# Loads ordered by contraction index and five jobs of the first pair summed together, in the first phase of a hybrid retention/mLSTM layer on eight cores

## The chip, the cores and the metric

One Trainium2 chip, all eight of its cores, one launch. The metric is the device time in microseconds of the slowest core. The cores share nothing during the run: each holds its own window of tokens and works through the others' tokens for the keys and values it needs. All numbers of instructions below are those of core 5, the slowest core of the profiled execution.

## The reference

One layer, float32 throughout. A modulation vector comes from the conditioning, the normalised input is modulated, one projection gives all queries, keys, values and gates, two bidirectional mixers (retention and mLSTM) run on it, and an output projection and a squared-ReLU MLP follow:

```python
mod = (silu(cond) @ w_ada + b_ada); sh1, sc1, g1, sh2, sc2, g2 = split(mod, 6)
h = rms_norm(x, norm1_g) * (1 + sc1) + sh1
proj = h @ w_in     # rq, rk, rv, rg, mqk, mv, mo, mgate; D = 1024, each block 512 wide
s_new = s * chunk_decay + einsum('bhsd,bhse->bhde', ki * to_end, vi)     # retention state
x = x + g1 * (concat(retention, mlstm) @ w_out)
x = x + g2 * (square(relu(rms_norm(x, norm2_g) * (1 + sc2) + sh2) @ w_ff1) @ w_ff2)
```

## The kernel before

Four phases run one after another, each in a block of its own: `other_tokens`, `own_projection`, `attention`, `output_mlp`. The change is in `other_tokens` (from L158), which takes the first 44% of the span.

`other_tokens` computes, for the tokens of the other cores, the retention keys (rk), retention values (rv), mLSTM keys (mk), mLSTM values (mv) and the mLSTM gates. Tokens come in 14 tiles of 128, in 7 pairs (`PAIRS`), two tiles and their borders (260 columns) in one buffer x. Contraction is over D = 1024, in 8 steps k of 128 (`KT`). Each product of two float32 matrices is three matmuls (`product`, L101: low times high, high times low, high times high), so both operands are split: ScalarE rounds a tile (high), and VectorE or GpSimd subtracts it from the raw tile (low).

A pair is 13 jobs (`JOBS`, L174), each summed over all k into one of five PSUM banks in turn: gate; rk, rv, mv for each of the two tiles (24 matmuls of 512 columns each); mk for each of four heads (24 matmuls of 260 columns); two transposes T of the finished keys. Between them TensorE does small work written into the same list: `sum_squares(p+1)` behind rk 1 (column sums for the norm of the next pair, once VectorE's `sum_tiles(p+1)` is done), `spread_norms(p+1)` behind rv 1, and `retention_state(2p)` and `(2p+1)` behind mk 1 and mk 3 (keys times weighed values, after VectorE's `rotate` and `weigh_values`). Every engine runs its own list in the written order, so an instruction that waits holds back all behind it on that engine.

Ahead of the first pair, 8 loads of w_ada (1 MB each, 16 rows of the modulation, two to a load), the gate weights and 8 pieces of w_in (1 MB each, a half of rk, rv, mk or mv in k) go in this order through `stage`, three slots of 1 MB (`SLOTS`, L162). SyncE issues them at L330 in order, each once its slot has been used up: a modulation load after its two sums (VectorE L668), a piece after its low part (VectorE L699, or GpSimd L828 for pieces 1, 4 and 7, `BY_POOL`). ScalarE rounds a piece at L444. In the modulation order of w_ada, the gain of any slice of x is known only when all 16 rows are summed, so `modulate(0)` and the first job come after all of that. After the weights, the slots of `stage` serve as the pair's own buffers: slot 0 for raw keys, values and the valid mask, slot 1 for the convolution and keys, slot 2 for rk and its rotation. SyncE's loads behind the pieces are x of pair 1 (L294), then taps, valid mask and row mask.

ScalarE also issues DMAs: four of gate rows in each pair (L458) and two quarters of a modulation row at a time (L404, `load_quarters`), which VectorE sums at L627 (`sum_quarters`) at seven points of a pair.

## Time and profile before

| | us |
|---|---|
| Three timed runs, median (lowest to highest) | 1075.02 (1073.3 to 1078.48) |
| The profiled execution, its own time | 1076.26 |
| Its span on core 5 (cores from 1053.6 to 1074.1) | 1074.1 |
| TensorE matmul busy | 916.7 (85%) |
| VectorE, ScalarE, GpSimd busy | 578.0, 368.6, 110.8 |
| Mean granted TensorE clock, core 5 | 0.904 |

Time runs from the span's start. A line of a timeline gives start, duration, engine and source line, what is written from what, the shape, a count and, in square brackets, how long the engine was idle before it and who released it. Matmuls are pipelined, so the distance of two starts is the cost of one, not its duration. The granted clock is 1.00 at the full level and 0.50 at half of it. PE is TensorE's matmul, PEld its weight load, DVE VectorE, ACT ScalarE, POOL GpSimd; a q behind the name (SPq, ACTq) is the DMA issue by that engine.

### The profile page before, as it was taken

How to read it: one execution, taken by the hardware profiler on the slowest of the kernel's cores; microseconds unless marked ns; L12 is line 12 of the kernel's file. 1: busy time of each engine (PE TensorE's matmuls, PEld its weight loads, DVE VectorE, ACT ScalarE, POOL GpSimd, SP SyncE). 2: the span in 40 equal slices, each digit the busy share in tenths (PEclk: the TensorE clock that was granted, in tenths of full speed). 3: DMA queues.
4: the chain of work that ended last, by engine and by line, in shares of the span. 5: the costliest groups of instructions: out<-in, count | busy, mean ns of one | idle time of the engine just before them, and what ended most of it. 6: DMA issues, size and time to landing. Idle time of an engine off the chain costs nothing. (4 is left out here: it accounts for less than half of the span.)

```text
span 1074.1 us, 13920 instructions; the slowest of 8 cores (1053.6 to 1074.1 us)
## 1 busy us (share of the span) xinstructions
PE 916.7 (85%) x5494; PEld 822.9 (77%) x5494; DVE 578.0 (54%) x1089; ACT 368.6 (34%) x588; POOL 110.8 (10%) x54
## 2 busy tenths in 40 slices
PE   0377899999999999648898866999979899999995
PEld 0265788888888888548887865467759799999995
DVE  3756547465656555846367753342235666774442
ACT  4341524242424242245413211531114455543330
POOL 0032000000000000006533320110000000000000
PEclk9988899999999999958989987695659899999997
DMA  8862323232223241165335634000007277455431
GB/s 246 275 214 74 88 67 85 83 89 81 83 82 97 67 127 43 36 195 189 117 99 157 151 88 134 14 1 0 2 3 277 84 229 257 157 164 163 151 113 45
DMA packets 71920, 124.21 MB, mean 116 GB/s; under 512 B 7984, under 2 KB 49712, under 8 KB 70704
## 3 DMA queue, kind: packets, MB, share of 16 engines
q1 hardware_dynamic: 53520, 102.68, 30.6%
q10 hardware_dynamic: 18336, 20.66, 6.8%
q8 instruction: 43, 0.70, 0.3%
q14 instruction: 21, 0.17, 0.1%
HBM read 113.03 MB, written 10.15 MB: 115 GB/s over the span
## 5 line engine op out<-in xcount | busy, mean ns | idle before, releaser
L107 PE MATMUL oth_acc<-oth_w,oth_hT 128*128 128x512 f32 x336 | 135.5, 403 | 2.5 <-DVE oth_w L699 2.4
L108 PE MATMUL oth_acc<-oth_w,oth_hT 128*128 128x512 f32 x336 | 132.9, 396 | 0.0
L109 PE MATMUL oth_acc<-oth_w,oth_hT 128*128 128x512 f32 x336 | 132.8, 395 | 0.0
L107 PE MATMUL mlp_acc<-mlp_yT,mlp_w 128*128 128x294 f32 x320 | 98.9, 309 | 7.1 <-DVE mlp_yT L2029 4.8
L109 PE MATMUL mlp_acc<-mlp_yT,mlp_w 128*128 128x294 f32 x320 | 97.1, 304 | 0.0
L108 PE MATMUL mlp_acc<-mlp_yT,mlp_w 128*128 128x294 f32 x320 | 97.0, 303 | 0.0
L1275 POOL TENSOR_TENSOR own_w<-own_raw,own_w 128x2048 fp32r<-128x2048 f32 x15 | 68.7, 4583 | 87.4 <-ACT own_w L1013 87.4
L107 PE MATMUL mlp_acc<-mlp_fT,mlp_w 128*128 128x294 f32 x256 | 77.0, 301 | 0.0
L107 PEld LDWEIGHTS oth_acc<-oth_w,oth_hT 128*128 128x128 f32 x336 | 64.0, 191 | 16.7 <-DVE oth_w L699 2.6
L108 PE MATMUL mlp_acc<-mlp_fT,mlp_w 128*128 128x294 f32 x256 | 76.3, 298 | 0.0
L109 PE MATMUL mlp_acc<-mlp_fT,mlp_w 128*128 128x294 f32 x256 | 76.1, 297 | 0.0
L109 PEld LDWEIGHTS oth_acc<-oth_w,oth_hT 128*128 128x128 f32 x336 | 63.5, 189 | 15.0
L108 PEld LDWEIGHTS oth_acc<-oth_w,oth_hT 128*128 128x128 f32 x336 | 63.9, 190 | 13.4
L107 PE MATMUL oth_acc<-oth_hT,oth_w 128*128 128x260 f32 x224 | 65.1, 290 | 4.8 <-POOL oth_w L828 4.8
L107 PEld LDWEIGHTS mlp_acc<-mlp_yT,mlp_w 128*128 128x128 f32 x320 | 61.9, 193 | 8.4 <-DVE mlp_w L1989 4.9
L1989 DVE TENSOR_TENSOR mlp_w<-first_raw,mlp_w 128x1024 fp32r<-128x1024 f32 x36 | 44.1, 1224 | 39.8 <-ACT mlp_w L1895 39.6
L109 PE MATMUL oth_acc<-oth_hT,oth_w 128*128 128x260 f32 x224 | 64.3, 287 | 0.0
L108 PE MATMUL oth_acc<-oth_hT,oth_w 128*128 128x260 f32 x224 | 64.3, 287 | 0.0
L1989 DVE TENSOR_TENSOR mlp_w<-mlp_raw,mlp_w 128x1024 fp32r<-128x1024 f32 x36 | 44.1, 1224 | 36.0 <-ACT mlp_w L1895 34.1
L107 PE MATMUL own_acc<-own_hT,own_w 128*128 128x296 f32 x192 | 63.2, 329 | 0.0
L108 PEld LDWEIGHTS mlp_acc<-mlp_yT,mlp_w 128*128 128x128 f32 x320 | 62.1, 194 | 0.0
L109 PEld LDWEIGHTS mlp_acc<-mlp_yT,mlp_w 128*128 128x128 f32 x320 | 62.0, 194 | 0.0
(301 smaller groups left out, 2110.5 us busy)
## 6 DMA issues: line engine op xcount, KB each, us to landing
own_raw<-in_w_in SPq DMA_DIRECT2D x16, 1024.0 KB, 6.4
first_raw<-in_w_ff SPq DMA_DIRECT2D x32, 512.0 KB, 4.1
mlp_raw<-in_w_ff SPq DMA_DIRECT2D x32, 512.0 KB, 4.0
oth_ada<-in_w_ada ACTq DMA_DIRECT2D x96, 128.0 KB, 2.3
oth_stage<-in_w_ada SPq DMA_DIRECT2D x8, 1024.0 KB, 9.9
oth_stage<-in_w_in SPq DMA_DIRECT2D x8, 1024.0 KB, 7.1
x<-in_x_other SPq DMA_DIRECT2D x7, 1040.0 KB, 8.3
mlp_ada<-in_w_ada SPq DMA_DIRECT2D x8, 512.0 KB, 5.4
```

The source lines that it names most:

```text
L107: pe.matmul(acc, left(1, k), right(0, k), start=(first and k == 0), stop=False)
L108: pe.matmul(acc, left(0, k), right(1, k), start=False, stop=False)
L109: last = pe.matmul(acc, left(0, k), right(0, k), start=False, stop=(final and k == n - 1))
L1275: pool.tensor_tensor(w[:, j, 1, :, :], raw[:, n % 2, :, :], w[:, j, 0, :, :].bitcast(F32), ALU.subtract).then_inc(w_lo, 1)
L1989: dve.tensor_tensor(w[:, n % RING, 1, :, :], raw_of(n), w[:, n % RING, 0, :, :].bitcast(F32), ALU.subtract).then_inc(w_lo, 1)
```

## The change

1. The modulation loads are ordered by k: each brings row k of the shift and row k of the scale, so that after two loads the gain of two k is known. The first four pieces of w_in bring two k each of both rk and rv, the last four are as before. `LOADS` is the new order; SyncE goes through it and each load waits until its slot's last content is used up. The first four pieces all use slot 0. x of pair 0 is loaded first, right behind cond.
2. TensorE sums gate, rk 0, rv 0, rk 1 and rv 1 of pair 0 together (`stream`), two k at a time into five banks, as the low parts of piece and h of these k arrive.
3. The order of jobs in every pair is now gate, rk 0, rv 0, rk 1, rv 1, the four mk, mv, T. `retention_state(2p)` comes behind rv 1, `(2p+1)` behind mk 1. `sum_squares(p+1)` is still behind rk 1.
4. VectorE's and ScalarE's orders follow: x of pair 0 is squared and normalised between modulation sums; all low parts of weights are VectorE's; pieces 4 and 5 are rounded ahead of pair 0's gate copy and split behind `weigh_values(0)`, pieces 6 and 7 behind `normalise(1)`; keys 0 and 1 are taken later in each pair, and in the last pair the scan of the gates comes ahead of `rotate(1)`.

No arithmetic is added or removed. The diff, without the declarations and helpers that only rename (`loaded`, `split_weights` on ScalarE and VectorE, `finish_modulation` for two k in place of all, `split_chunk`, and waits for `w_lo` in place of `split_of`):

```diff
-    JOBS = ["gate", ("rk", 0), ("rv", 0), ("mk", 0), ("mk", 1), ("rk", 1), ("rv", 1), ("mk", 2), ("mk", 3),
+    JOBS = ["gate", ("rk", 0), ("rv", 0), ("rk", 1), ("rv", 1), ("mk", 0), ("mk", 1), ("mk", 2), ("mk", 3),
             ("mv", 0), ("mv", 1), ("T", 0), ("T", 1)]
-    BY_POOL = range(1, PIECES, 3)
+    STREAMED = JOBS[0:5]
+    LOADS = [("ada", 0), ("gate", 0), ("ada", 1), ("piece", 0), ("ada", 2), ("ada", 3), ("piece", 1), ("ada", 4), ("ada", 5),
+             ("piece", 2), ("ada", 6), ("ada", 7), ("piece", 3), ("piece", 4), ("piece", 5), ("piece", 6), ("piece", 7)]
+    SLOT = [n % 3 for n in range(13)] + [1, 0, 1, 0]
+    PIECES = 8
...
+        def consumed(load):
+            kind, i = load
+            if kind == "ada":
+                return ada_sum, 2 * (i + 1)
+            return (wg_lo, 1) if kind == "gate" else (w_lo, i + 1)
...
+            if i < CHUNKS:
+                k = slice(i * CK, (i + 1) * CK)
+                return (raw_.rearrange("p (b k n) -> p b k n", b=2, k=CK), w[:, 0:2, 0, k, :], w[:, 0:2, 1, k, :])
...
+            load_x(0)
+            for n, load in enumerate(LOADS):
+                kind, i = load
+                if SLOT[n] in SLOT[:n]:
+                    sp.wait_ge(*consumed(LOADS[max(e for e in range(n) if SLOT[e] == SLOT[n])]))
...
+                elif i < CHUNKS:
+                    src = a["w_in"][RK:RV + 1, :, i * CK:(i + 1) * CK, :].rearrange("b p k n -> p b (k n)")
+                    dst = dst.rearrange("p (b n) -> p b n", b=2)
...
-                if n == SLOTS - 1:
-                    load_x(0)
+                if load == ("piece", 2):
                     sp.dma_start(rope[:, :, :, :], a["rope_other"][0]).then_inc(rope_loaded, 16)
-                if n == ADA:
                     sp.dma_start(state[:, :, :, :], a["st_ret"]).then_inc(s_loaded, 16)
...
             def modulate(g, after=lambda c: None):
                 act.wait_ge(xn_ready, g + 1)
-                act.wait_ge(gain_step, 4)
                 for k in range(KT):
+                    if k % CK == 0:
+                        if g == 0:
+                            split_weights(k // CK)
+                        act.wait_ge(gain_step, 2 * (k // CK + 1) if g == 0 else 2 * CHUNKS)
                     last = act.activation(x[:, k, columns(g)], x[:, k, columns(g)], ACT.Identity, scale=keep["gain1"][:, k:k + 1],
...
+            act.wait_ge(cond_ready, 1)
+            square(0)
...
+            act.wait_ge(*loaded(("gate", 0)))
+            act.activation(wg[:, 0, :], stage[:, SLOT[LOADS.index(("gate", 0))], 0:KT * NG + P - NG], ACT.Copy).then_inc(wg_hi, 1)
+            modulate(0, lambda c: round_chunk(0, c))
             act.wait_ge(lg_dve, 2)
...
+            split_weights(4)
+            split_weights(5)
...
                     if p == 0 and t == 0:
-                        act.wait_ge(*split_of(PIECES - 3))
+                        act.wait_ge(ada_sum, 2 * KT)
                     act.wait_ge(turned, 2 * p + t)
                     act.wait_ge(k_stored, 16 * 2 * p)
                     act.activation(rkpre, src, ACT.Copy, scale=KSCALE).then_inc(act_read, 1)
                     if t == 0:
                         square(p + 1)
                         load_quarters(POINTS * p + 1)
+                    if t == 1 and p == 0:
+                        split_weights(6)
+                        split_weights(7)
+                    if t == 0:
                         if p:
                             soften(p)
...
+            def stream():
+
+                for k in range(KT):
+                    if k % CK == 0:
+                        pe.wait_ge(h_lo, k // CK + 1)
+                        pe.wait_ge(w_lo, k // CK + 1)
+                    ends = {"first": (k == 0), "final": (k == KT - 1)}
+                    for q, job in enumerate(STREAMED):
+                        bank = acc[:, q, :]
+                        if job == "gate":
+                            last = product(pe, bank[:, 0:PW], 1, lambda c, _: wg[:, c, k * NG:k * NG + P],
+                                           lambda c, _: hT[:, c, k, :], **ends)
+                        else:
+                            cols = slice(job[1] * TH + 1, job[1] * TH + 1 + P)
+                            last = product(pe, bank, 1, lambda c, _: hT[:, c, k, cols],
+                                           lambda c, _: w[:, BLOCK_OF[job[0]], c, k, :], **ends)
+                        if k == KT - 1:
+                            last.then_inc(done, 1)
...
-                    last.then_inc(done, 1)
+                    if p or job not in STREAMED:
+                        last.then_inc(done, 1)
                     if job == ("rk", 1):
                         sum_squares(p + 1)
                     if job == ("rv", 1):
                         spread_norms(p + 1)
+                        retention_state(2 * p)
                     if job == ("mk", 1):
-                        retention_state(2 * p)
-                    if job == ("mk", 3):
                         retention_state(2 * p + 1)
...
+            def sum_modulation(k):
+                dve.wait_ge(*loaded(("ada", k)))
+                for c in range(2):
+                    dst = stage[:, SLOT[LOADS.index(("ada", k))], c * D:(c + 1) * D]
+                    dve.scalar_tensor_tensor(out=dst, in0=dst, scalar=1.0, in1=cond[:, :], op0=ALU.mult, op1=ALU.mult,
+                                             accum_out=mods[:, c * KT + k:c * KT + k + 1]).then_inc(ada_sum, 1)
...
+            sum_modulation(0)
+            sum_tiles(0)
+            dve.wait_ge(lg_act, 3)
+            dve.tensor_scalar(keep["lg"][:, :], logit[:, :], 0.0, None, ALU.min).then_inc(lg_dve, 1)
+            dve.wait_ge(lg_dve, 1)
+            dve.tensor_tensor(keep["lg"][:, :], keep["lg"][:, :], lgabs[:, :], ALU.subtract).then_inc(lg_dve, 1)
+            average(0)
+            sum_modulation(1)
+            normalise(0)
+            for c in range(CHUNKS):
+                if c:
+                    sum_modulation(2 * c)
+                    sum_modulation(2 * c + 1)
+                finish_modulation(c)
+                split_weights(c)
+                split_chunk(0, c)
...
                 rotate(0)
                 weigh_values(0)
+                if p == 0:
+                    split_weights(4)
+                    split_weights(5)
                 sum_quarters(POINTS * p)
-                dve.wait_ge(k_ready, p)
-                take_keys(0)
-                take_keys(1)
                 if p == 0:
                     dve.wait_ge(s_loaded, 16)
                     dve.wait_ge(cdec_ready, 8)
...
                     dve.wait_ge(scaled, 2 * HEADS)
                 sum_tiles(p + 1)
                 sum_quarters(POINTS * p + 1)
-                add_state(2 * p)
                 average(p + 1)
                 sum_quarters(POINTS * p + 2)
                 if p:
                     gate_rows(p)
+                if p == PAIRS - 1:
+                    scan_gates()
                 rotate(1)
                 weigh_values(1)
+                add_state(2 * p)
+                normalise(p + 1)
+                if p == 0:
+                    split_weights(6)
+                    split_weights(7)
+                dve.wait_ge(k_ready, p)
+                take_keys(0)
+                take_keys(1)
                 sum_quarters(POINTS * p + 3)
-                normalise(p + 1)
                 take_keys(2)
                 take_keys(3)
+                add_state(2 * p + 1)
                 sum_quarters(POINTS * p + 4)
                 if p == PAIRS - 1:
                     sum_tiles(GROUPS - 1)
-                    scan_gates()
...
             root(0)
             pool.wait_ge(wg_hi, 1)
-            pool.tensor_tensor(wg[:, 1, :], stage[:, ADA % SLOTS, 0:KT * NG + P - NG], wg[:, 0, :].bitcast(F32), ALU.subtract
-                               ).then_inc(wg_lo, 1)
-            for i in BY_POOL:
-                src, hi, lo = piece_memory(i)
-                pool.wait_ge(w_hi, i + 1)
-                pool.tensor_tensor(lo, src, hi.bitcast(F32), ALU.subtract).then_inc(w_lo[1], 1)
+            pool.tensor_tensor(wg[:, 1, :], stage[:, SLOT[LOADS.index(("gate", 0))], 0:KT * NG + P - NG], wg[:, 0, :].bitcast(F32),
+                               ALU.subtract).then_inc(wg_lo, 1)
```

## Rows read from the trace of the kernel before

**Rows 1.** Busy time in stretches: stretch, length, per engine; then clock, DMA share, GB/s.
```profile
20.00:30.00 10.00, 0.00 (x0) 0.00 (x0) 6.04 (x7) 2.14 (x2) 0.00 (x0) 1.00 1.00 324
80.00:90.00 10.00, 3.03 (x25) 2.82 (x24) 2.15 (x7) 3.82 (x4) 4.66 (x1) 0.84 0.44 140
300.00:350.00 50.00, 49.31 (x290) 43.23 (x290) 29.92 (x73) 17.61 (x27) 0.85 (x1) 1.00 0.26 75
```

**Rows 2.** Timeline of TensorE, pair 0 and the start of pair 1.
```profile
48.34 0.56 PE L107 MATMUL oth_acc<-oth_hT,wg 128*128 128x260 f32 x1 [12.32 <-DVE oth_hT L611]
...
90.79 2.04 PE L523 MATMUL oth_st<-oth_vw,oth_stage 128*128 128x128 f32 x8 [7.75 <-DVE oth_vw L711]
...
99.16 0.83 PE L507 MATMUL oth_norm<-ones,oth_ssum 128*128 128x1 f32 x6 [0.27 <-DVE oth_ssum L595]
...
129.04 0.56 PE L107 MATMUL oth_acc<-oth_hT,wg 128*128 128x260 f32 x1 [4.09 <-DVE oth_hT L611]
```

**Rows 3.** Timeline of TensorE, a steady pair: gate, rk 0, mk 0, the next gate.
```profile
236.94 0.36 PE L107 MATMUL oth_acc<-oth_hT,wg 128*128 128x260 f32 x1 [0.68 <-DVE oth_hT L611]
...
239.91 0.40 PE L107 MATMUL oth_acc<-oth_w,oth_hT 128*128 128x512 f32 x1
...
251.04 0.28 PE L107 MATMUL oth_acc<-oth_hT,oth_w 128*128 128x260 f32 x1
...
289.64 0.36 PE L107 MATMUL oth_acc<-oth_hT,wg 128*128 128x260 f32 x1 [0.68 <-DVE oth_hT L611]
```

**Rows 4.** Timeline of VectorE, the same pair: values weighed, tiles summed.
```profile
251.24 0.69 DVE L711 TENSOR_TENSOR oth_vw<-oth_acc,oth_wdec 128x512 f32<-128x512 f32 x1 [2.71 <-PE oth_acc L109]
...
257.33 1.96 DVE L592 TENSOR_REDUCE oth_ssum<-oth_sq 128x260 f32<-128x1040 f32 x1
260.44 1.96 DVE L592 TENSOR_REDUCE oth_norm<-oth_sq 128x260 f32<-128x1040 f32 x1 [1.14 <-ACT oth_sq L376]
262.43 0.42 DVE L595 TENSOR_TENSOR oth_ssum<-oth_ssum,oth_norm 128x260 f32<-128x260 f32 x1
```

**Rows 5.** Timeline of the start: norms spread, x normalised.
```profile
34.58 1.45 PE L77 MATMUL oth_norm<-ident,oth_mean 128*128 128x128 f32 x6 [2.60 <-POOL oth_mean L818]
...
37.17 2.31 DVE L604 TENSOR_TENSOR x<-x,oth_norm 128x2080 f32<-128x2080 f32 x1
```

**Rows 6.** Instructions on the slots, to 92 us: duration ns min/median/max, first and last start, form.
```profile
L668 DVE SCALAR_TENSOR_TENSOR oth_stage<-oth_stage,oth_cond x16: 1212/1219/1704, 10.2 to 43.4; 128x1024 f32<-128x1024 f32 x16
...
L444 ACT ACTIVATE oth_w<-oth_stage x8: 1890/1912/1920, 52.3 to 80.3; 128x2048 fp32r<-128x2048 f32 x8
...
L699 DVE TENSOR_TENSOR oth_w<-oth_stage,oth_w x5: 2291/2293/5336, 54.3 to 76.6; 128x2048 fp32r<-128x2048 f32 x5
```

**Rows 7.** DMA issues around 32, 57, 75 and (two) 87 and 120 us: KB, us to landing.
```profile
oth_stage<-in_w_ada SPq DMA_DIRECT2D x1, 1024.0 KB, 6.6
...
oth_stage<-in_w_in SPq DMA_DIRECT2D x1, 1024.0 KB, 5.2
...
x<-in_x_other SPq DMA_DIRECT2D x1, 1040.0 KB, 8.3
...
oth_stage<-in_valid_other SPq DMA_DIRECT2D x2, 130.0 KB, 3.1
```

**Rows 8.** Timelines of ScalarE (gate, rk 0) and VectorE (quarters ahead of softening), pair 0.
```profile
82.15 0.45 ACT L453 ACTIVATE oth_ssum<-oth_acc,oth_gbias 16x256 f32<-16x256 f32 x1
...
87.19 0.60 ACT L467 ACTIVATE oth_stage<-oth_acc 128x512 f32<-128x512 f32 x1 [4.59 <-issue]
...
121.99 0.08 DVE L627 DVE_READ_ACCUMULATOR oth_ada<-oth_ada,oth_cond 128x1 f32 x1
```

**Rows 9.** Timeline of VectorE, last pair: the scan of the gates and the last average.
```profile
440.25 7.80 DVE L648 TENSOR_TENSOR_SCAN grows<-grows,oth_zero 32x1792 f32<-32x1792 f32 x2
...
458.23 0.15 DVE L599 TENSOR_SCALAR oth_mean<-oth_norm 128x3 f32<-128x3 f32 x1
```

**Rows 10.** Timeline of TensorE in the next phase: eight small products behind two waits.
```profile
574.35 1.13 PE L1123 MATMUL own_st<-own_vw,x 128*128 128x129 f32 x8 [1.45 <-issue]
...
585.23 2.02 PE L1123 MATMUL own_st<-own_vw,x 128*128 128x129 f32 x8 [2.29 <-DVE sml L1246]
```

More of the change, by code:

```diff
@@ L482, in _ @@
                 src = take(("mv", 0))
+                if p == 0:
+                    act.wait_ge(w_lo, PIECES)
                 act.wait_ge(v_stored, 16 * 2 * p)
@@ L542, in parts @@
                             if p == 0 and job[1] == 0:
-                                pe.wait_ge(*split_of(2 * BLOCK_OF[job[0]] + half_))
+                                pe.wait_ge(w_lo, 2 * BLOCK_OF[job[0]] + half_ + 1)
                             yield half_ * KT // 2, half_ == 0, half_ == 1
-                    if job == "gate":
+                    if p == 0 and job == "gate":
+                        stream()
+                    if p == 0 and job in STREAMED:
+                        pass
+                    elif job == "gate":
                         for k in range(KT):
@@ new lines, in finish_modulation @@
+            def finish_modulation(c):
+                k = slice(c * CK, (c + 1) * CK)
+                both = [v[:, 0:2 * KT].rearrange("p (j k) -> p j k", j=2)[:, :, k] for v in (keep["mod"], mods, b_ada)]
+                dve.wait_ge(ada_sum, 2 * (c + 1) * CK)
+                dve.tensor_tensor(both[0], both[1], both[2], ALU.add).then_inc(gain_step, 1)
+                dve.wait_ge(gain_step, 2 * c + 1)
+                dve.scalar_tensor_tensor(out=keep["gain1"][:, k], in0=both[0][:, 1, :], scalar=1.0, in1=norm1[:, k],
+                                         op0=ALU.add, op1=ALU.mult).then_inc(gain_step, 1)
```

99 lines of the change are left out of this document (30 added, 69 removed).

## The prediction, made before the changed kernel had run

> **What bounds the kernel now.** I read the stages first [rows 1]. In a steady pair TensorE is busy 49.3 of 50 us at the full clock: such a pair costs its matmuls and nothing else. In pair 0 it is busy 3.0 of 10 us around 85 us. The timeline of TensorE there [rows 2] gives the first job at 48.34, a wait of 7.75 us before the retention products of 90.79, the sums of squares of pair 1 at 99.16 and the first job of pair 1 at 129.04. Two steady pairs start at 236.94 and 289.64 [rows 3], so a pair takes 52.7 us, and pair 0, from 48.34 to 129.04, takes 80.7. What can be won is therefore in pair 0 (28 us, and some of the 48 before it); what can be lost is there too, and in any steady pair in which the new order makes TensorE wait, because nothing hides a wait there.
>
> The sum below is for core 5, the slowest, whose profiled execution took 1076.26 us (span 1074.1); the three timed runs have a median of 1075.02.
>
> **Part 1, the start.** x now goes ahead of the first modulation load and its squares right behind cond. At saturation a core moves 324 GB/s [rows 1], so a 1 MB load costs 3.2 us of queue: the first sums on VectorE move from 10.2 to some 12.5 (10.2 to 13.4). Then in the new VectorE order: two sums of 1.15 us in cadence (2.3; a row with 1.22 overlaps its successor), sum of tiles 5.5 (as 257.33 to 262.85, [rows 4]), at 20.3; the logarithms behind the squares on ScalarE end near 21.2; average near 22.1; sums of load 1 to 24.5, with the power and the spreading (1.45 at the low clock [rows 5]) beside them and up to 25.6; normalising 2.31 [rows 5], 27.9. ScalarE rounds piece 0 (1.91), VectorE splits it (2.29 [rows 6]) and its slice of h (0.65): TensorE's stream starts at 32.9, 15.4 us before the old first job.
>
> **Part 2, the turns.** Piece c uses slot 0, which is free only when VectorE has split piece c-1. So each further chunk costs landing + ScalarE 1.91 + VectorE 2.29 + 0.15 of hand-overs. Landing alone: 5.2 us for a w_in load, 6.6 for a modulation load [rows 7]; the new pieces have the short rows of the latter and the source of the former, so I take the middle, 5.9, and a turn of 10.25 (9.55 to 10.95). The modulation sums between (4 of 1.15, 4.6) fit in it. Piece 3 is split at 32.2 + 3 x 10.25 = 63.0 (60.8 to 65.1). TensorE has per chunk two k of 3 matmuls at 0.12 and 12 at 0.23, 6.3 us warm, up to 12.5 cold; it waits between chunks and ends the five jobs at 70 to 72. The old kernel ended rv 0 at 83 and rv 1 after 99.16 + 6, so by this count alone the stream is far ahead. Its matmuls cost the same: rk 0 to rv 0 in the steady pair shows no cost for changing bank.
>
> A rule of the Trainium skill, DMA: Bandwidth & Descriptors, section "Anatomy of one DMA": a fixed part of about 2 us, then bytes over 436 GB/s. By it a lone piece lands in 4.4 us, an estimate, and the three turns would be 4.5 us shorter in all; the lone loads of this trace took 5.2 and 6.6, so the sum goes by those.
>
> **Part 3, what stands behind the stream.** The end of pair 0 isn't set by those five jobs but by the chain to pair 1's sums of squares, for TensorE's order has sum_squares(1) behind rk 1 and spread_norms(1) and retention_state(0) behind rv 1, before any mk. Piece 5 waits for the split of piece 3: 63.0 + 5.2, rounded at 70.2. ScalarE's order has the gate copy behind that rounding; from there to the copy of rk 0 it took 5.04 us (82.15 to 87.19, four row DMAs and two quarter loads issued between [rows 8]): 75.2. Rotating and weighing, from 87.19 to 90.6 before: 78.6. Only then VectorE splits pieces 4 and 5, 4.5 us: 83.1. SyncE issues its loads in order, so piece 7 and, behind it, x of pair 1 wait for the split of piece 5. x is issued at 83.5; before, it was issued at 74.87. It lands 8.3 us later behind one piece [rows 7] and here behind two, 9.2: 92.7. Squares 1.1, sum of tiles 5.5: TensorE can sum at 99.3, where it did at 99.16. But before it had only rv 1, mk 2, mk 3, mv 0, mv 1 and T ahead of it; now all four mk, having idled since 71. Rest: column sums 1.4, average and power 1.4, spreading 1.45, retention 1.7, four mk 11.7, cold start 1.3, retention 0.8, two mv 11.3, T 1.0 = 32.1, end at 131.4 against 125.0.
>
> VectorE is later still. After 99.2: quarters, average and the wait for the next quarter load to 104.3; rotate, weigh, add state, normalise 6.4 to 110.7; splits of 6 and 7, 4.5, to 115.2. The valid mask is issued behind piece 7's split and takes 3.1 [rows 7], so take_keys starts at 118.8; keys, quarters, state 4.2; convolution to keys ready 6.85 from about 123, 130; quarters 131 to 133. From there to the first job of pair 1 it was 7.0 us (122.04 to 129.04, softening, rounding and splitting in a row [rows 8, 2]): 139. Pair 0 ends at 139 where it ended at 129.04: **+10 us**, +5 to +14 with the ends of part 2 (2.1 each way), 2 for the start and 1 to 3 for the quarter loads.
>
> GpSimd loses its three splits (no gain by itself: in the new order VectorE's four of 2.29 lie in the turns above). The sixteen small exponentials of ScalarE now lie after chunk 3 and hide behind the landing of piece 5.
>
> **Part 4, a steady pair.** rk 1 and rv 1 now follow rv 0 at once, but sum_squares(p+1) stays behind rk 1. VectorE can sum the tiles only after weigh_values(0): it reads rv 0 at 251.24, 14.3 us after the pair's start, quarters to 15.7, then 5.5 for the two reductions with a square between [rows 4]: 21.2. TensorE ends rk 1 at 14.1 + 5.55 = 19.65 ([rows 3]: 14.1 for gate, rk 0, rv 0, of which 2.97 is the gate). Before, mk 0, mk 1 and a retention product (6.6 us) lay between. New wait: 1.6 us in each of pairs 1 to 5, **+8.0 us**. Queued behind it: rv 1, the spreading, the retention, all the mk, so nothing catches up. Pair 6 reduces 148 columns, not 260, and is just in time. The rest of the order I followed through the pair with the same rows: rotate(1) waits for the retention product until 29.2, keys are ready at 51.0 where mv 1 ends at 52.6, so T isn't late; margin for ScalarE's rounding about 0.3 us, so up to +0.4 a pair on top.
>
> **Part 5, pair 6.** The scan (7.8 us [rows 9]) moves ahead of rotate(1). Retention 13, now behind mk 1, then waits for weigh_values(1) until 37, where TensorE is at 32.7: 4.4 us, perhaps a cold start. But the scan no longer lies between mk 3 and the average of the last group, which sets the end (458.23, with a wait of 12.25 us on TensorE before it). VectorE from the last keys: state, quarters, sum of tiles, convolution, state, average 14.8 us, ending at 62.9 of the pair where it was 63.2. **-0.4 us**, -3 (clock stays up) to +1.
>
> **Sum**: 10 + 8.0 - 0.4 = +17.6 for core 5, and the other cores run the same program. From the median 1075.0: **1092 us**.
>
> **The rivals.**
> A, faster: the chain of part 3 doesn't hold, since x of pair 1 or piece 5 comes much earlier than I have it. Then mk 0 would start when pieces 4 and 5 are split, at 83, and T would end 83 + 25 + 1 = 109, some 15 us ahead of before; with part 4 that is 1075 - 15 + 8 = 1068. It decides at a landing of x before about 83. For it: the stream is 15 us ahead. Against it: SyncE's order, which leaves x no way past piece 7. The point at which the kernel as a whole breaks even is 18 us earlier keys in pair 0.
> B, the wait of part 4 is hidden (VectorE reads rv 0 earlier, or the reductions overlap): 1092 - 8 = 1084. Against it: 5.5 us is the same in every pair.
> C, the 1.6 us wait lets the clock fall to 1.2 GHz in each pair. Cold stretches of 2.7 to 5.4 us cost half their length: +1.4 to 2.7 in five pairs, 1092 + 10 = 1102. Rows speak both ways: behind a wait of 1.45 eight small products took 1.13, behind 2.29 they took 2.02 [rows 10]; 1.6 is nearer to the first.
> D, gains and losses cancel (pair 0 breaks even and pair 6 gains 3, B too): within 5 us of 1075.
>
> **How the numbers follow.** Forecast 0.62, B 0.12, C 0.12, D 0.06, A 0.08. Forecast alone: 1075 + 5 + 6 - 3 = 1083 to 1075 + 14 + 10 + 1 = 1100. The range takes in C and B's middle: 1081 to 1103. Half a per cent (5.4 us) is about what a measurement can tell from no change: faster 0.08 (A), same 0.06 (D), slower 0.86.
>
> **What the new profile would show.** First stream matmul near 33; piece loads some 10 us apart; TensorE idle from 71 to 99 before the column sums L507; x of pair 1 issued after 80; first gate matmul of pair 1 near 139; 1.6 us idle before L507 in pairs 1 to 5 and a period of 54.3; a wait near 4 us before a retention product in pair 6. I'd be wrong if x of pair 1 were issued before 75, if the period stayed 52.7, or if the stages behind (own projection, attention, MLP), which start later by the same amount, took up the shift.

## The result and the profile after

The changed kernel takes 1106.26 us (median of four runs, 1104.37 to 1110.94) against 1075.14 for the kernel before (four runs, 1073.3 to 1078.48): a ratio of 1.028, 95% interval 1.026 to 1.031. It is slower by 31 us, where 17 were forecast. The profiled execution took 1106.73 us; its slowest core, core 4, has a span of 1105.1, and the rows below are of that core. Some executions of any of these kernels are slower, with a lower granted clock on the cores of one half of the chip; every median and ratio here is of the other executions.

The stretches that answer to [rows 1], by the same view (stretch, length, busy time of TensorE, its weight load, VectorE, ScalarE, GpSimd; granted clock, DMA share, GB/s), and four stretches of the stream:

```profile
80.00:90.00 10.00, 0.00 (x0) 0.00 (x0) 6.39 (x9) 0.60 (x1) 0.00 (x0) 0.63 0.14 35
270.00:310.00 40.00, 38.65 (x228) 33.81 (x227) 25.50 (x60) 13.45 (x19) 0.85 (x1) 1.00 0.10 30
...
23.00:35.00 12.00, 2.56 (x11) 2.42 (x12) 8.29 (x13) 3.65 (x5) 2.67 (x2) 1.00 0.55 124
35.00:47.00 12.00, 7.88 (x31) 6.21 (x30) 7.93 (x13) 3.54 (x4) 0.00 (x0) 0.92 0.95 290
47.00:59.00 12.00, 8.75 (x30) 6.88 (x30) 7.28 (x12) 3.54 (x4) 0.00 (x0) 0.78 0.94 273
59.00:71.00 12.00, 9.39 (x31) 7.36 (x31) 8.46 (x13) 4.94 (x6) 0.00 (x0) 0.73 0.74 247
```

Around 85 us TensorE does nothing at all; in the steady pairs it keeps the full clock in spite of its new wait; and in the middle of the stream the DMA engines are the busiest part, with a share of 0.95 at 290 GB/s and of 0.94 at 273 (0.74 at 247 in the last stretch).

TensorE's timeline after, for [rows 2] and [rows 3]: the four chunks of the stream, the column sums of pair 1, the gate of pair 1, then a steady pair.

```profile
34.65 0.56 PE L107 MATMUL oth_acc<-oth_hT,wg 128*128 128x260 f32 x1 [7.34 <-DVE oth_hT L653]
...
46.91 0.59 PE L107 MATMUL oth_acc<-oth_hT,wg 128*128 128x260 f32 x1 [4.12 <-DVE oth_hT L653]
...
59.53 0.58 PE L107 MATMUL oth_acc<-oth_hT,wg 128*128 128x260 f32 x1 [3.78 <-DVE oth_hT L653]
...
70.91 0.38 PE L107 MATMUL oth_acc<-oth_hT,wg 128*128 128x260 f32 x1 [2.08 <-DVE oth_hT L653]
...
108.29 1.44 PE L526 MATMUL oth_norm<-ones,oth_ssum 128*128 128x1 f32 x6 [29.25 <-DVE oth_ssum L638]
...
147.83 0.56 PE L107 MATMUL oth_acc<-oth_hT,wg 128*128 128x260 f32 x1 [8.00 <-DVE oth_hT L653]
...
205.05 0.36 PE L107 MATMUL oth_acc<-oth_hT,wg 128*128 128x260 f32 x1 [0.69 <-DVE oth_hT L653]
...
226.24 0.83 PE L526 MATMUL oth_norm<-ones,oth_ssum 128*128 128x1 f32 x6 [1.35 <-DVE oth_ssum L638]
...
259.39 0.36 PE L107 MATMUL oth_acc<-oth_hT,wg 128*128 128x260 f32 x1 [0.71 <-DVE oth_hT L653]
```

The first job now starts at 34.65, but TensorE then idles 29.25 us ahead of three tiny column sums (the row counts six), with every key job queued behind them; the first of these could have run from 91 on, when its weights, pieces 4 and 5, were split. The steady pair takes 259.39 - 205.05 = 54.3 us, and 1.35 of it is a wait that [rows 3] doesn't have.

Where the 31 us are is read from one instruction that every pair has: ScalarE's read of the gate job (L453 before, L466 after), and the first rounding of the own phase. The table is worked out from the timelines of ScalarE, as the mean over the eight cores of each profiled execution; its last column is the timed median. The kernel before, timed again beside each group of runs, had medians of 1073.8 to 1077.2, so the ratios below, each against that one, compare better than the last column does.

```
                   gate read 0   0 to 1   1 to 6   6 to own   own to end   median
before                79.8        52.1    263.5      70.5       598.1      1075.1
after                 77.6        73.8    274.0      67.1       600.5      1106.3
order alone           80.8        61.4    275.5      67.3       598.7      1094.1
order, late sums      81.5        51.5    263.8      68.3       596.6      1074.5
scans alone           79.9        52.1    263.5      70.4       597.8      1073.7
after, sums in rv 1   75.7        73.2    263.6      68.2       598.3      1089.7
after, x early        76.0        63.5    274.1      67.6       596.8      1089.4
after, tables later   75.4        73.4    275.7      67.4       597.9      1102.0
after, pieces first   86.9        71.8    276.2      67.9       597.9      1112.3
after, less loaded    73.9        72.2    274.2      67.6       602.3      1099.0
after, all edits      76.2        55.3    263.7      68.8       600.0      1073.8
all edits and two     77.5        52.0    265.3      68.0       598.4      1073.6
softening later       82.2        50.0    260.5      70.4       598.7      1070.1
order and softening   81.6        47.8    263.4      68.3       596.2      1070.3
```

So the change gives -2.2 in the start, +21.7 in pair 0, +10.6 over five pairs, -3.4 in the last, and +2.4 behind it. Not all of this is the change: the last column of stretches runs from 596.2 to 602.3 in kernels whose later phases are the same; the start of those with the old loads from 79.8 to 82.2; and the start of those with an unchanged stream (after, sums in rv 1, x early) from 75.7 to 77.6, with the last chunk of the stream at 69.0 and 68.8 in the mean in the two later kernels and at 70.9 in this one. Differences of some 2 us in the start and the stream tell nothing. In the three kernels with the softening moved (last three rows), ScalarE softens ahead of the read that ends pair 0, so that this read comes later than the job it belongs to; there I go by the first gate matmul of pair 1.

### The profile page after: what moved, and what is told of

Same layout as the page of the kernel before. It is cut to its first block and busy times, and to the rows that moved or that the text cites. A ratio compares the mean times of both kernels' runs of the same rounds, so it can differ in the third digit from the quotient of the medians.

```text
span 1105.1 us, 13928 instructions; the slowest of 8 cores (1081.0 to 1105.1 us)
## 1 busy us (share of the span) xinstructions
PE 931.1 (84%) x5494; PEld 831.3 (75%) x5494; DVE 585.7 (53%) x1098; ACT 367.7 (33%) x588; POOL 96.7 (9%) x51
## 5 line engine op out<-in xcount | busy, mean ns | idle before, releaser
L107 PE MATMUL oth_acc<-oth_w,oth_hT 128*128 128x512 f32 x336 | 136.5, 406 | 0.0
L109 PE MATMUL oth_acc<-oth_w,oth_hT 128*128 128x512 f32 x336 | 136.0, 405 | 0.0
L108 PE MATMUL oth_acc<-oth_w,oth_hT 128*128 128x512 f32 x336 | 136.0, 405 | 0.0
L107 PE MATMUL mlp_acc<-mlp_yT,mlp_w 128*128 128x294 f32 x320 | 99.9, 312 | 7.1 <-DVE mlp_yT L2088 4.8
L108 PE MATMUL mlp_acc<-mlp_yT,mlp_w 128*128 128x294 f32 x320 | 98.1, 306 | 0.0
L109 PE MATMUL mlp_acc<-mlp_yT,mlp_w 128*128 128x294 f32 x320 | 98.0, 306 | 0.0
L109 PEld LDWEIGHTS oth_acc<-oth_w,oth_hT 128*128 128x128 f32 x336 | 65.2, 194 | 15.3
L1334 POOL TENSOR_TENSOR own_w<-own_raw,own_w 128x2048 fp32r<-128x2048 f32 x15 | 68.8, 4594 | 90.2 <-ACT own_w L1072 90.2
L107 PEld LDWEIGHTS oth_acc<-oth_w,oth_hT 128*128 128x128 f32 x336 | 65.6, 195 | 14.2
L108 PEld LDWEIGHTS oth_acc<-oth_w,oth_hT 128*128 128x128 f32 x336 | 65.5, 195 | 14.1
L107 PEld LDWEIGHTS mlp_acc<-mlp_yT,mlp_w 128*128 128x128 f32 x320 | 62.7, 196 | 8.5 <-DVE mlp_w L2048 4.9
L107 PE MATMUL own_acc<-own_hT,own_w 128*128 128x296 f32 x192 | 65.6, 342 | 0.0
L108 PEld LDWEIGHTS mlp_acc<-mlp_yT,mlp_w 128*128 128x128 f32 x320 | 63.1, 197 | 0.0
L398 ACT ACTIVATE x<-x,mod,gain 128x260 f32<-128x260 f32 (+1 forms) x72 | 35.4, 571 | 83.0 <-DVE x L647 83.0
```

Source lines behind the costliest of these rows:

```text
L107: pe.matmul(acc, left(1, k), right(0, k), start=(first and k == 0), stop=False)
L108: pe.matmul(acc, left(0, k), right(1, k), start=False, stop=False)
L109: last = pe.matmul(acc, left(0, k), right(0, k), start=False, stop=(final and k == n - 1))
L398: last = act.activation(x[:, k, columns(g)], x[:, k, columns(g)], ACT.Identity, scale=keep["gain1"][:, k:k + 1], bias=keep["mod"][:, k:k + 1])
L1334: pool.tensor_tensor(w[:, j, 1, :, :], raw[:, n % 2, :, :], w[:, j, 0, :, :].bitcast(F32), ALU.subtract).then_inc(w_lo, 1)
```

## The experiments

**The job order apart from the loads.** Two kernels built on the one before. The first moves the gate scans alone; the second adds the new job order, VectorE's order that goes with it, and nothing of the loads or the stream.

```diff
+                if p == PAIRS - 1:
+                    scan_gates()
                 rotate(1)
...
                     sum_tiles(GROUPS - 1)
-                    scan_gates()
```

> The kernel before, with one line of the change alone: in the last pair the two gate scans stand on VectorE ahead of the second rotation, not behind the sums over the own tokens. Theory (the changed kernel is 3.3 us shorter from the gate read of pair 6 to the first rounding of the own phase, because the scans no longer stand in the chain behind the keys): about 1072, that stretch 67 us against 70.4. Rival (the 3.3 us come from the new job order of that pair): 1075, stretch unchanged.

Measured: ratio 1.000 (0.998 to 1.003), stretch to the own phase 70.4. The theory fell: on core 5 the average of the last group stands 60.0 us behind the gate read of its pair in both kernels. The scans push rotate(1) back, and the retention products that read its keys now wait 4.93 us.

```diff
-    JOBS = ["gate", ("rk", 0), ("rv", 0), ("mk", 0), ("mk", 1), ("rk", 1), ("rv", 1), ("mk", 2), ("mk", 3),
+    JOBS = ["gate", ("rk", 0), ("rv", 0), ("rk", 1), ("rv", 1), ("mk", 0), ("mk", 1), ("mk", 2), ("mk", 3),
```

> The kernel before with its loads, its pieces and its pair 0 start as they were, and only the job order of a pair (both retention tiles first), the VectorE order that goes with it, and the early scans. Theory (the steady loss comes from the job order alone: TensorE waits 1.3 to 1.4 us for the tile sum ahead of the column sums, and some more for the split): pairs of 54.3 to 55.5 us against 52.7, gate read 1 to gate read 6 at 272 to 274 us against 263.4, total 1080 to 1084; the gate read of pair 1 within 3 us of 131.9. Rival 1 (the start of the changed kernel shifts the later pairs' loads and so makes them longer): pairs of 52.7, total 1072. Rival 2 (most of the 19.5 us lost in pair 0 is the job order too): gate read 1 at over 140 and total over 1090.

Measured: 1094.10, ratio 1.020 (1.015 to 1.025), above the expected total. The steady loss comes from the order, as expected, and is somewhat larger (275.5 us where 272 to 274 were expected), and the last pair has the gain (3.2 us): it needs the order, and the scans alone don't bring it. But where the theory had pair 0 unchanged, rival 2 holds: the gate read of pair 1 moves from 131.8 to 142.2 with the old loads and the old start. TensorE's timeline in this kernel, core 4, says how.

```profile
99.25 1.44 PE L507 MATMUL oth_norm<-ones,oth_ssum 128*128 128x1 f32 x6 [23.28 <-DVE oth_ssum L594]
```

In the mean of the cores the sums come at 97.2 as they did at 97.4 before; the 20 to 24 us ahead of them, once filled by two key jobs and others, are empty.

**The place of the column sums.** In the changed kernel, for pairs 1 to 6 only:

```diff
-                    if job == ("rk", 1):
+                    if p == 0 and job == ("rk", 1):
                         sum_squares(p + 1)
...
+                            if p and half_ and job == ("rv", 1):
+                                sum_squares(p + 1)
                             yield half_ * KT // 2, half_ == 0, half_ == 1
```

> The changed kernel with the column sums of the next pair on TensorE issued between the halves of the second retention value job instead of behind the second key job, in pairs 1 to 6; all else as it is. Theory: the wait of 1.35 us goes, with some 0.3 us of slower matmuls behind it, in each of the pairs: 54.3 falls to 52.7, total about 1097 (1106.3 minus 6 times 1.6). Rival (VectorE is the next late one: its average, the second rotation and the weighing all come 3 us later, so that the retention products or the split of the next pair wait instead): the pairs stay at 54 to 55 and the total at 1103 to 1106.

Measured: 1089.69, ratio 1.015 (1.011 to 1.019). Gate read 1 to gate read 6 falls from 274.0 to 263.6, the 263.5 of before. The rival falls. Of the 16.6 us in the median 10.4 are here; the rest lies outside the edited pairs, 2.5 of it ahead of pair 1. It gives more than 1.6 us a pair because some pairs lost more than the wait: in the changed kernel the gates of pairs 5 and 6 on core 4 start behind 1.84 and 1.82 us of idle time instead of 0.7. There VectorE waits 0.98 and 0.68 us for two modulation quarters behind the keys, ScalarE can't issue the next two until these are summed, and its rounding stands behind that issue. In this kernel pair 6 has 0.68 again.

In the kernel with the order alone, and in pair 0 too (behind the third key job's first half there):

```diff
-                    if job == ("rk", 1):
-                        sum_squares(p + 1)
-                    if job == ("rv", 1):
+                    if job == (("rv", 1) if p else ("mk", 3)):
                         spread_norms(p + 1)
+                    if job == (("rv", 1) if p else ("mk", 1)):
                         retention_state(2 * p)
-                    if job == ("mk", 1):
+                    if job == (("mk", 1) if p else ("mk", 3)):
                         retention_state(2 * p + 1)
...
+                            if half_ and job == (("rv", 1) if p else ("mk", 2)):
+                                sum_squares(p + 1)
```

> The kernel before with the new job order of a pair and the early scans, as in the run of that order alone, but the column sums of the next pair later on TensorE: in pairs 1 to 6 between the halves of the second retention value job, in pair 0 between the halves of the third key job (spread and retention products behind the jobs that follow). Theory (the place of the column sums is all that the new order costs: TensorE stood 23.3 us ahead of them in pair 0 with key jobs ready behind, and 1.35 us in the others): gate read 1 back from 142.2 to 132 to 134, pairs of 52.7, total 1071 to 1076. Rival (the new order also makes VectorE's keys late, whatever TensorE does): gate read 1 at 138 or later, total over 1080.

Measured: 1074.49, ratio 0.998 (0.996 to 0.999), with gate read 1 at 133.0 where 132 to 134 were expected. From 1.020 to 0.998 by the place of three small matmuls and, in pair 0, of the spreading and the retention products: that is the whole price of the new job order.

**The chain to pair 1 in the changed kernel.**

```diff
                 sp.dma_start(dst, src).then_inc(slot_loaded[SLOT[n]], 16)
+                if load == ("piece", 5):
+                    load_x(1)
```

> The changed kernel with the tokens of pair 1 loaded right behind weight piece 5 (issued near 71 us instead of 91.2), ahead of pieces 6 and 7. Theory (the chain from that load decides pair 0): it lands near 80, the tile sums follow the splits of pieces 4 and 5 at 91, the column sums come at 98 instead of 108.3, the taps and the valid row follow the last split at 113 instead of 123.7, and the gate read of pair 1 comes at 142 instead of 151.4: total about 1096. Rival (pieces 6 and 7 behind their slots, and the key chain behind them, decide): the column sums come earlier but the gate read of pair 1 does not by more than 3 us: total 1103 or more.

Measured: 1089.36, ratio 1.016 (1.011 to 1.020); gate read 1 at 139.5 instead of 151.4, and the column sums at 96.9 in the mean instead of 108.5. So the chain from that load decides pair 0 in this kernel. It brings back 11.9 of the 19.6 us that gate read 1 had lost, some 2 of which are the spread of the stream; TensorE still idles 18 to 21 us ahead of the sums.

**Why the stream's turns are long.** Three kernels on the changed one. The first moves the two small tables:

```diff
-                if load == ("piece", 2):
+                if load == ("piece", 3):
                     sp.dma_start(rope[:, :, :, :], a["rope_other"][0]).then_inc(rope_loaded, 16)
```

> The changed kernel with the rotation table and the retention state (640 KB together) loaded behind weight piece 3 instead of behind piece 2. Theory (landings are long because loads of one core share its DMA rate): piece 2 lands in about 7 us instead of 8.3, piece 3 later by as much or more as the load now stands behind it; the stream ends within 1 us of before this edit; total 1104 to 1107. Rival (the landing does not depend on what is queued behind it): piece 2 stays at 8.3 and nothing moves.

Measured: 1101.99, ratio 1.024 (1.021 to 1.027), an interval that overlaps with the changed kernel's. On core 4 the time from the issue of pieces 1, 2 and 3 to their rounding is 7.3, 7.9 and 7.2 us (8.1, 8.4 and 7.1 in the changed kernel). Piece 1, which has no table beside it, gained as much as piece 2, piece 3 didn't get longer, and the last chunk starts at 68.8 in the mean, as in the two kernels with the stream unchanged. No effect of the tables is shown.

The second turns the order within each three loads:

```diff
-    LOADS = [("ada", 0), ("gate", 0), ("ada", 1), ("piece", 0), ("ada", 2), ("ada", 3), ("piece", 1), ("ada", 4), ("ada", 5),
-             ("piece", 2), ("ada", 6), ("ada", 7), ("piece", 3), ("piece", 4), ("piece", 5), ("piece", 6), ("piece", 7)]
+    LOADS = [("ada", 0), ("gate", 0), ("ada", 1), ("piece", 0), ("ada", 2), ("piece", 1), ("ada", 3), ("ada", 4), ("piece", 2),
+             ("ada", 5), ("ada", 6), ("piece", 3), ("ada", 7), ("piece", 4), ("piece", 5), ("piece", 6), ("piece", 7)]
```

> The changed kernel with the order within each three loads turned: each weight piece ahead of the second modulation load of its chunk. Theory (the pace of the stream is one slot's turn: landing plus rounding plus splitting of the load that comes last; a modulation load needs two sums, 2.3 us, and no rounding): the turns fall from 12.1 us to 10 to 11, the last chunk of the stream starts at 65 to 68 instead of 70.9, gate read 1 at 146 to 149, total 1101 to 1104. Rival (the DMA rate of the core sets the pace): landings grow by what is saved, the last chunk stays at 70 to 71 and the total at 1105 to 1107.

Measured: 1112.26, ratio 1.034 (1.029 to 1.039), worse than either expected. The turns grow to 13.2, 18.5 and 15.5 us on core 4. VectorE splits a piece only behind the gain of its chunk, and that now waits for a load queued behind the piece; the piece keeps its slot meanwhile, and the load after next is late.

The third leaves out the second half of five modulation loads, with the same instructions on every engine:

```diff
                     dst = dst.rearrange("p (c k) -> p c k", c=2)
+                    if i >= 3:
+                        src, dst = src[:, 0:1, :], dst[:, 0:1, :]
```

> The changed kernel, but modulation loads 3 to 7 bring only their first half (512 KB instead of 1 MB each); the second half of each is the data left in the slot, so the modulation of the later chunks is wrong, with the same instructions on every engine. Theory (in the stream the DMA engines are the bound: each turn moves 3.1 MB at 290 GB/s, 10.9 us, with the engines at a share of 0.94): landings of pieces 1 to 3 fall from 8.0, 8.3 and 7.1 to 5.5 to 6.5 us, the turns from 12.3, 12.6 and 11.4 to 10 to 11 (first one less), and the last chunk starts at 66 to 67 instead of 70.9; gate read 1 comes 3 to 5 us earlier and the total falls to 1101 to 1104. Rival (a landing is the price of one transfer, whatever else is under way): landings stay at 7 to 8 and the last chunk at 70 to 71.

Measured: 1099.04, ratio 1.021 (1.017 to 1.026). The last chunk starts at 67.2 in the mean of the cores against 70.9 (69.0 and 68.8 in the other two kernels with the full stream), x of pair 1 is issued at 87.4 against 91.1 (89.2 with the sums moved). TensorE's timeline of core 0 has the stream at last at the forecast turn:

```profile
33.94 0.56 PE L107 MATMUL oth_acc<-oth_hT,wg 128*128 128x260 f32 x1 [7.34 <-DVE oth_hT L655]
...
43.43 0.39 PE L107 MATMUL oth_acc<-oth_hT,wg 128*128 128x260 f32 x1 [1.32 <-DVE oth_hT L655]
...
53.12 0.39 PE L107 MATMUL oth_acc<-oth_hT,wg 128*128 128x260 f32 x1 [3.13 <-DVE oth_hT L655]
...
63.18 0.39 PE L107 MATMUL oth_acc<-oth_hT,wg 128*128 128x260 f32 x1 [1.93 <-DVE oth_hT L655]
```

Turns of 9.5, 9.7 and 10.1 us (12.7, 11.2 and 13.0 on core 0 of the changed kernel). On core 4, though, the first two stay at 12.6 and 12.2, with the DMA share at 0.63 and 174 GB/s from 35 to 47. The clearest part is piece 3: it lands in 6.2 us in the mean of the cores, where the three kernels with the full stream have 7.9 to 8.1. Pieces 1 and 2 land in 7.0 and 6.8, where those have 6.6 to 7.6 and 7.0 to 7.6. So what a core loads beside a piece lengthens the landing, and it explains 1.6 to 3.7 us of the stream; the rest differs between cores that run the same program, and no run here tells what the other cores' loads do to it. The shorter rows of the new pieces aren't the reason: on core 0 here these pieces land in 5.2, 5.4 and 5.8 us.

**Versions meant to be faster.** All that the runs pointed to, on the changed kernel: x of pair 1 behind piece 5, pieces 4 and 5 split ahead of rotate(0) and 6 and 7 ahead of the average, late column sums in all pairs (in pair 0 in the second key job), tables behind piece 3.

```diff
+                if p == 0:
+                    split_weights(4)
+                    split_weights(5)
                 rotate(0)
                 weigh_values(0)
-                if p == 0:
-                    split_weights(4)
-                    split_weights(5)
...
-                    if job == ("rk", 1):
-                        sum_squares(p + 1)
+                            if half_ and job == (("rv", 1) if p else ("mk", 1)):
+                                sum_squares(p + 1)
```

> The changed kernel with all that the runs point to: tokens of pair 1 loaded behind piece 5; pieces 4 and 5 split ahead of the first rotation and 6 and 7 ahead of the average; column sums of the next pair between the halves of the second retention value job, in pair 0 of the second key job (spread and retention products behind the key jobs); rotation table and state behind piece 3. Theory: TensorE goes from the stream into the key jobs at 83 without the idle 29 us, the valid row lands at 100, gate read 1 comes at 122 to 128 (151.4 in the changed kernel, 131.8 in the kernel before), pairs of 52.7, total 1064 to 1070, under both kernels. Rival (VectorE's chain of pair 0 has no room: splits, sums, rotation and keys follow each other whatever TensorE does): gate read 1 at 132 to 140, total 1075 to 1082.

Measured: 1073.78, ratio 0.997 (0.995 to 0.999); gate read 1 at 131.6, as before the change. That misses the theory and is just under what the rival has (132, and 1075). TensorE's timeline of core 4:

```profile
69.34 0.39 PE L107 MATMUL oth_acc<-oth_hT,wg 128*128 128x260 f32 x1 [3.09 <-DVE oth_hT L657]
...
95.27 1.44 PE L529 MATMUL oth_norm<-ones,oth_ssum 128*128 128x1 f32 x6 [9.88 <-DVE oth_ssum L642]
...
127.91 0.56 PE L107 MATMUL oth_acc<-oth_hT,wg 128*128 128x260 f32 x1 [7.64 <-DVE oth_hT L657]
```

And VectorE's timeline of the same kernel and core:

```profile
82.87 1.43 DVE L786 TENSOR_TENSOR oth_stage<-oth_stage,oth_rope 128x256 f32<-128x256 f32 x4 [3.60 <-ACT oth_stage L483]
...
95.82 4.49 DVE L735 TENSOR_TENSOR oth_w<-oth_stage,oth_w 128x2048 fp32r<-128x2048 f32 x2
...
125.69 0.42 DVE L687 SCALAR_TENSOR_TENSOR grows<-grows,oth_stage 64x256 f32<-64x256 f32 x1 [4.59 <-ACT oth_stage L437]
```

TensorE waits 17.5 us in two places for VectorE, which from 87 to 121 us has no gap of 2 us: sums, splits, rotation, keys, convolution follow each other, as the rival says. The last row is work of pair 0 (the gate rows) that stands in front of pair 1's split. It stands there before the change too, so it was moved in the kernel before, and here together with an earlier copy of the first keys:

```diff
                 load_quarters(POINTS * p + 6)
-                if p == 0:
-                    soften(0)
...
+                if p == 0:
+                    soften(0)
                 load_quarters(POINTS * p + 7)
```

> The kernel before, with the softening of the gate rows of pair 0 (two table loads and three short operations on ScalarE, three on VectorE) moved behind the rounding and splitting of pair 1's activations; nothing of the change. Theory: the first job of pair 1 waits 3.9 us for that split; the split moves from 124.6 to about 120, gate read 1 from 131.8 to 128, total 1071 to 1073. Rival (the end of pair 0's last value job sets that split anyway): nothing over 1 us.

> The kernel of the earlier run that joined all edits, with two more in pair 0: the gate rows are softened behind the rounding and splitting of pair 1's activations, and ScalarE copies the first retention keys ahead of its four row transfers and two modulation loads (the first two quarter sums on VectorE follow the tile sums). Theory: the first rotation starts at 79.5 instead of 82.9, the tile sums end 4 to 5 us earlier, the split of pair 1 no longer stands behind the softening (7.6 us of idle TensorE ahead of it): gate read 1 at 120 to 124 against 131.6, total 1064 to 1068, under both kernels. Rival (the landing of pair 1's tokens at 79 and VectorE's splits are the chain): gate read 1 at 126 to 129, total 1070 to 1072.

Measured, first: 1070.11, ratio 0.995 (0.993 to 0.997), 5.5 us under before by the ratio. The wait ahead of the first job of pair 1, 3.9 to 4.2 us before, is 0.7 on every core. From the first gate matmul of pair 0 to that of pair 1 it takes 77.0 us in the mean instead of 80.0, and pair 1 takes 52.7 instead of 54.3. Second: 1073.56, ratio 0.998 (0.996 to 1.000), above both the theory and the rival. Its pair 1 starts earlier (first gate matmul at 123.4 in the mean, 126.6 in the kernel that joined the edits; on core 4 at 120.77, the sums at 91.68), but gate read 2 is at 183.2 where the softening alone in the kernel before has 182.0: the column sums of pair 2 wait 2.37 us on core 4, and what pair 0 gained is partly given back in pair 1.

The last run joined the order with the late sums and the softening:

> The kernel before with its loads and pieces, joined from two earlier runs: the new job order with the late column sums (alone 0.998 of before), and the softening of pair 0's gate rows behind the split of pair 1 (alone 0.995 of before). Theory (they act in different places: the second in pairs 0 and 1, the first in pair 0 by 1.4 us and in the last pair by 2.2 us): the gains add, 0.991 to 0.994 of before, 1066 to 1070. Rival (both shorten the same chain in pair 0, and there is nothing left in the last pair on the slowest core): 0.995 to 0.998.

Measured: 1070.28, ratio 0.995 (0.993 to 0.997). The two gains in full would be 0.9925, outside that interval, so on the slowest core they don't add up, as the rival says; a part of the second (the theory's 0.994) isn't excluded. The mean span of the cores is 1057.4 against 1061.8 with the softening alone and 1064.0 before, in one execution each.

## Why the prediction was too low

The direction and the mechanisms were right; 1092 with a range to 1103 was not. By its own steps:

**Part 1** gave 32.9 for the first stream matmul; it was 34.65 (34.6 to 35.6 on the eight cores). Off by 1.7.

**Part 2 is the step that failed**: the term "landing, 5.9", and with it the turn of 10.25. Landings of pieces 1, 2 and 3, by the DMA issues of the profile after, one row a piece:

```profile
oth_stage<-in_w_in SPq DMA_DIRECT2D x1, 1024.0 KB, 8.0
...
oth_stage<-in_w_in SPq DMA_DIRECT2D x1, 1024.0 KB, 8.3
...
oth_stage<-in_w_in SPq DMA_DIRECT2D x1, 1024.0 KB, 7.1
...
oth_stage<-in_w_in SPq DMA_DIRECT2D x1, 1024.0 KB, 5.0
```

The turns were 12.3, 12.6 and 11.4 on this core, 12.0 in the mean of the cores, where pieces 1 to 3 land in 7.8: 7.8 + 1.91 + 2.29 + 0.15 = 12.15, so rounding, splitting and hand-overs were right and the landing carries the whole miss. The 5.9 was the middle of two landings [rows 7], and the 5.2 for a w_in load was the shortest of eight in the same trace. Three others of them, by the DMA issues of the profile before:

```profile
oth_stage<-in_w_in SPq DMA_DIRECT2D x1, 1024.0 KB, 7.1
...
oth_stage<-in_w_in SPq DMA_DIRECT2D x1, 1024.0 KB, 6.8
...
oth_stage<-in_w_in SPq DMA_DIRECT2D x1, 1024.0 KB, 8.5
```

The eight run from 5.2 to 9.2, with a mean of 7.2, which gives a turn of 11.6; and the 6.6 of the modulation load wasn't a lone one, as the next was issued 2.4 us behind it. A turn also moves three loads of 1 MB, 3.1 MB: at 290 GB/s that alone is 10.9 us, where my range for the turn ended, and at the 324 GB/s of [rows 1] it is 9.7. Only piece 5, the fourth row after the change, had the engines nearly to itself: 5.0. By the Trainium skill's DMA: Bandwidth & Descriptors, section "Anatomy of one DMA", a lone load of 1 MB would land in an estimated 4.4 us; the page fitted this to transfers that GpSimd issues, these are SyncE's, and of the rows here the 5.0 comes nearest to it.

**Part 3** had the right chain, and each link has its row, 7 to 9 us late throughout. ScalarE's timeline of pair 0:

```profile
82.95 0.60 ACT L480 ACTIVATE oth_stage<-oth_acc 128x512 f32<-128x512 f32 x1 [4.94 <-issue]
...
101.59 1.07 ACT L384 ACTIVATE oth_sq<-x 128x1040 f32<-128x1040 f32 x1 [18.04 <-DMA x<-in_x_other]
```

VectorE's, with the splits of pieces 4 and 5, the first two keys and the finished keys:

```profile
86.32 4.48 DVE L731 TENSOR_TENSOR oth_w<-oth_stage,oth_w 128x2048 fp32r<-128x2048 f32 x2
...
127.28 0.76 DVE L793 TENSOR_TENSOR oth_stage<-oth_acc,oth_stage 128x260 f32<-128x260 f32 x2 [3.58 <-DMA oth_stage<-in_valid_other]
...
137.25 1.23 DVE L853 SCALAR_TENSOR_TENSOR oth_stage<-oth_stage 128x1024 f32<-128x1024 f32 x1 [1.13 <-ACT oth_stage L497]
```

And SyncE's, the issue of pair 1's tokens:

```profile
91.20 0.55 SPq L305 DMA_DIRECT2D x<-in_x_other  x1
```

Forecast and measured: copy of rk 0 at 75.2 and 82.95; x issued at 83.5 and 91.20; column sums at 99.3 and 108.29; keys taken from 118.8 and 127.28; keys ready at 130 and 138.5; gate of pair 1 at 139 and 147.83. The start and the turns bring 7.2 us of it (63.0 to 70.2 for the split of piece 3); the landing of x, 10.4 instead of 9.2, most of what is left up to the sums. I also added the +10 to core 5's 129.04, which is 2.0 later than the 127.1 of the mean core; so pair 0 ended 19.6 us later in the mean, by the gate reads, and not 10. The job order alone costs +10.4, with the old loads. The prediction had the reason in a subordinate clause, "having idled since 71", and put the cause on x's way past the pieces. Both matter: x earlier gave 11.9 back, and the sums behind the key jobs gave 9.2 in the kernel with the order alone. In the changed kernel itself the sums of pair 0 were moved only together with other edits, so their share there isn't shown.

**Part 4**: forecast a wait of 1.6 and a period of 54.3; measured 1.35 and 54.3 to 55.5 in pairs 2 to 5 of core 4, and 57.2 in pair 1, which takes 54.3 before in the mean. The forecast 8.0 us became 10.6: the late quarters of some pairs, of which I had allowed 0.4 a pair. Rival C didn't come: the granted clock of the stretch from 270 to 310 us is 1.00.

**Part 5**: forecast -0.4, measured -3.4. The wait for the retention products was there, 3.02 of the forecast 4.4, but the keys were finished 57.0 us behind the first gate matmul of that pair (58.7 before, on core 5), and less stands between them and the average. In the mean of the cores it is 56.4 instead of 58.9 us to the keys, and from there to the average 3.5 instead of 4.5. TensorE's timeline of core 4, the retention products and the last spreading:

```profile
460.70 1.30 PE L542 MATMUL oth_st<-oth_vw,oth_stage 128*128 128x128 f32 x8 [3.02 <-issue]
...
487.11 1.04 PE L77 MATMUL oth_norm<-ident,oth_mean 128*128 128x128 f32 x4 [4.55 <-POOL oth_mean L881]
```

Before, TensorE stood 12.25 us ahead of that spreading. So some 2.4 us come from earlier keys and 1.0 from behind them; which part of the new order brings either hasn't been tried, and the scans moved by themselves gave nothing.

**What is left**: the stages behind took 600.5 us in the mean against 598.1, and 608.8 on core 4, the slowest, whose clock was 0.878 (605.5 on core 5 before). The other runs have other cores slowest, so I name no cause. Parts 1 to 5 with measured sizes give -2.2 + 21.7 + 10.6 - 3.4 = 26.7, with the stages behind 29.1, which is what the mean spans differ by; the timed medians differ by 31.1. Against the forecast 17.6 that is 9.5 more in the start and pair 0, 2.6 more in the steady pairs, 3.0 less in the last, 2.4 behind them, and 2.0 between the mean and the slowest core.

## What to carry to other kernels

A small instruction in an in-order queue costs what stands ready behind it: when jobs are reordered, move the little sums and spreads that serve the next round with them, to the latest place at which their reader isn't late. Where loads come in a ring of slots, price a landing by those loads of the trace that overlap in the same way (here 7.2 us in the mean, against 7.8 measured), not by the shortest of them, and use the bytes at the rate at saturation as a floor for the turn. And before starting a stage earlier, follow VectorE through it: a version with the change's worst waits taken out came out 0.3% under the kernel before, while one misplaced piece of work found on the way gave 0.5% by itself.

## What was not expected of the hardware

Loads of the same size, from the same queue of the same core, took 5.0 us (piece 5), 7 to 8.3 (pieces 1 to 4) and 10.4 (x, 1040 KB, issued 0.4 us behind piece 7). Eight cores with one program had turns from 10.2 to 13.7 us, and with 2.5 MB less to load those of core 0 fell by 1.5 to 3.2 us while the first two of core 4 moved by 0.4 at most. Two executions of the same stream, in kernels that differ only behind it, had their last chunk 1.9 us apart in the mean of the cores. TensorE's clock, in 160:200 of the changed kernel at 0.96 and from there to the end of the steady pairs at 1.00, wasn't lowered by waits of 1.35 to 1.84 us once or twice a pair.
